# Convolution taps moved from GpSimd to VectorE and TensorE, and the layer norm behind them rearranged

## The edit

The taps on TensorE become 12, 12, 12 and 20 per tile; GpSimd and ScalarE make none but the one with the bias, and VectorE makes the rest: 18, 18, 18 and 10 per tile instead of 16, 16, 11 and 10. The mean's product takes each of the last two tiles when it is ready. TensorE sums each tile of squares by itself instead of sums of two made by GpSimd. w_hi and w_lo of one unit of pw2 are made ahead of the centring. The counts and widths of the idle matmuls change.

```diff
-TAPS_PE = [12, 12, 16, 16]
-TAPS_POOL = [2, 2, 3, 4]
+TAPS_PE = [12, 12, 12, 20]
...
@@ gpsimd
-            def add_taps(k):
-                pool.wait_ge(last_tap, k + 1)
-                for j in range(TAPS_POOL[k // 2]):
-                    no = pool_taps(k) + j
-                    pool.wait_ge(tap_product, no + 1)
-                    if j:
-                        pool.wait_ge(pool_tap, no)
-                    pool.tensor_tensor(T(cv, k), T(cv, k), sq_buf[no % 2], ALU.add).then_inc(pool_tap, 1)
-
...
-                add_taps(2 * p)
-                add_taps(2 * p + 1)
             add_tile(KD - 4)
             add_tile(KD - 3)
 
-            for p in range(KD // 2):
-                pool.wait_ge(sq_ready, SQ0["ln_var"] + 2 * p + 2)
-                pool.tensor_tensor(ln_sq_buf(2 * p), ln_sq_buf(2 * p), ln_sq_buf(2 * p + 1), ALU.add)\
-                    .then_inc(sum_added, 1)
@@ scalar
-                for j in range(TAPS_POOL[k // 2]):
-                    tap = CONV_W - 2 - j
-                    no = pool_taps(k) + j
-                    if no >= 2:
-
-                        act.wait_ge(pool_tap, no - 1)
-                    act.activation(sq_buf[no % 2], u_pad[:, k * UW + tap:k * UW + tap + SEQ], ACT.Copy,
-                                   scale=col("w_dw", k * CONV_W + tap)).then_inc(tap_product, 1)
...
+            w_hi_of(UNIT0["pw2"] + AHEAD, (UNIT0["pw2"] + AHEAD) % RING)
             load_sqrt(STAT_NO["ln_var"])
             act.wait_ge(mean_done, 1)
             for k in range(KD):
                 act.wait_ge(cen_ready, k + 1)
                 act.activation(ln_sq_buf(k), T(cv, k), ACT.Square, scale=float(D) ** -0.5).then_inc(sq_ready, 1)
-            w_hi_of(UNIT0["pw2"] + AHEAD, (UNIT0["pw2"] + AHEAD) % RING)
@@ tensor
             pe.wait_ge(out_read, TILE0["pw2"])
-            run_idle(0, 4)
+            run_idle(0, 2)
             pe.wait_ge(mean_add, KD - 2)
             pe.matmul(bank[4][:, :], cst[:, MEAN:MEAN + P], ssum[:, :], start=True, stop=False)
-            pe.wait_ge(cv_ready, KD)
-            pe.matmul(bank[4][:, :], cst[:, MEAN:MEAN + P], T(cv, KD - 2), start=False, stop=False)
-            pe.matmul(bank[4][:, :], cst[:, MEAN:MEAN + P], T(cv, KD - 1), start=False, stop=True)\
-                .then_inc(mean_done, 1)
+            for k in (KD - 2, KD - 1):
+                pe.wait_ge(cv_ready, k + 1)
+                last = pe.matmul(bank[4][:, :], cst[:, MEAN:MEAN + P], T(cv, k), start=False, stop=(k == KD - 1))
+            last.then_inc(mean_done, 1)
             run_idle(0, 2)
-            for p in range(KD // 2):
-                if p:
-                    run_idle(0, 1, P)
-                pe.wait_ge(sum_added, ADD0["ln_var"] + p + 1)
+            for k in range(KD):
+                pe.wait_ge(sq_ready, SQ0["ln_var"] + k + 1)
                 for b in range(NB):
-                    last = pe.matmul(bank[5][:, b:b + 1], T(ln_sq_buf(2 * p), b, P), cst[:, ONES:ONES + 1],
-                                     start=(p == 0 and b == 0), stop=(p == KD // 2 - 1 and b == NB - 1),
+                    last = pe.matmul(bank[5][:, b:b + 1], T(ln_sq_buf(k), b, P), cst[:, ONES:ONES + 1],
+                                     start=(k == 0 and b == 0), stop=(k == KD - 1 and b == NB - 1),
                                      skip_group_check=True)
+                if k in (1, 3, 5):
+                    run_idle(0, 1, 192)
             last.then_inc(stat_done, 1)
+            run_idle(0, 1, 256)
             spread("ln_var")
-            run_idle(0, 4)
+            run_idle(0, 1)
             tiles("pw2", 8, a_hi, a_lo, "conv")
@@ vector
             def taps_dve(p):
-                return CONV_W - 1 - TAPS_POOL[p] - TAPS_PE[p]
+                return CONV_W - 1 - TAPS_PE[p]
...
                     if q < 2:
-                        dve.wait_ge(pool_tap, pool_taps(c + 1))
+                        dve.wait_ge(last_tap, c + 1)
...
             add_pe_taps(KD // 2 - 1)
+            lo_ahead(UNIT0["pw2"])
 
             dve.wait_ge(mean_done, 1)
             for k in range(KD):
                 dve.tensor_tensor(T(cv, k), T(cv, k), bank[4][:, :], ALU.subtract).then_inc(cen_ready, 1)
-            lo_ahead(UNIT0["pw2"])
             take_r("ln_var")
```

More of the change, by code:

```diff
@@ L110 @@
     _s = _s + _n
-    if _name not in IN_M:
-        _a += max(_n - 2, 0) if _name != "ln_var" else KD // 2
+    if _name not in IN_M and _name != "ln_var":
+        _a += max(_n - 2, 0)
 R_NO = {name: i for i, name in enumerate(n for n, _ in STATS if "post" not in n and n != "ln_var")}
@@ L357, in program @@
         last_tap = sem("last_tap")
-        tap_product = sem("tap_product")
-        pool_tap = sem("pool_tap")
         dw_tap = sem("dw_tap")
@@ L443, in conv_step @@
             return first, taps
-        def pool_taps(c):
-            return sum(TAPS_POOL[k // 2] for k in range(c))
         def conv_bank(c):
```

## The computation

```python
def conformer_conv(h, w_pw1, b_pw1, w_dw, b_dw, ln_g, ln_b, w_pw2, b_pw2):
    u = h @ w_pw1 + b_pw1
    a, gate = jnp.split(u, 2, axis=-1)
    u = a * jax.nn.sigmoid(gate)
    u = jnp.pad(u, ((0, 0), (CONV_WIDTH - 1, 0), (0, 0)))
    u = lax.conv_general_dilated(u, w_dw[:, None, :], window_strides=(1,), padding='VALID',
                                 dimension_numbers=('NWC', 'WIO', 'NWC'),
                                 feature_group_count=D_MODEL) + b_dw
    u = jax.nn.silu(layer_norm(u, ln_g, ln_b))
    return u @ w_pw2 + b_pw2
```

## Baseline

| what | us |
|---|---|
| median of 3 runs | 1840.61 |
| the profiled execution, its own time / its span | 1840.78 / 1839.0 |
| busy in the span: PE, DVE, ACT, POOL | 1776.8, 988.1, 632.8, 228.8 |
| 704 to 747: PE, DVE, POOL busy of 43.00 | 40.36, 43.00, 11.36 |
| 802 to 810: PE, DVE busy of 8.00 | 5.62, 6.42 |
| mean granted clock 810 to 816, 816 to 822, 822 to 827, 827 to 840 | 1.00, 0.64, 0.75, 1.00 |
| POOL additions of taps (L567), 22 of them, mean | 1.568 |
| DVE adds the last bank of taps to cv (L1985 x2) | 807.25 to 808.53 |

### One profiled run, no edit

The page is one execution under the profiler, slowest core; times in us unless marked ns, Lnnn a source line. Parts: engine busy times, 40 slices in busy tenths (PEclk is TensorE's granted clock), DMA queues, the critical chain, the costliest instruction groups (busy, mean ns, idle before and its releaser), DMA issues.

```text
span 1839.0 us, 22032 instructions
## 1 busy us (share of the span) xinstructions
PE 1776.8 (97%) x8104; PEld 1440.8 (78%) x8104; DVE 988.1 (54%) x1299; ACT 632.8 (34%) x928; POOL 228.8 (12%) x200
## 2 busy tenths in 40 slices
PE   6999999999999999989999999999989999999997
PEld 5777878878888787768788888877767788888885
DVE  4566346663664379984743244236685564234433
ACT  4345234441343343434432122224264442212220
POOL 2100011110010122311120011000000111001111
PEclk9999899999999999999999999999999999999998
DMA  5212023333223223222133322321210223323321
GB/s 181 84 46 76 17 82 110 94 114 101 91 91 103 69 81 92 91 82 81 58 114 93 101 92 92 101 93 46 92 46 1 92 77 97 101 91 97 97 80 46
DMA packets 43844, 156.05 MB, mean 85 GB/s; under 512 B 4864, under 2 KB 4992, under 8 KB 43776
## 3 DMA queue, kind: packets, MB, share of 16 engines
q1 hardware_dynamic: 43632, 154.19, 26.1%
q10 hardware_dynamic: 144, 0.92, 0.1%
HBM read 153.00 MB, written 2.10 MB: 84 GB/s over the span
## 4 chain that ended last, share of the span: by engine, by line
PE 76%; DVE 13%; ACT 5%; issue 4%; POOL 0%; DMA 0%; ACTq 0%; DVEq 0%; POOLq 0%; SPq 0%
PE bank L1035 22%; PE bank L1036 21%; PE bank L1037 21%; DVE cv L1977 4%; DVE w_lo L1672 3%; PE bank L1170 1%; PE bank L1176 1%; PE bank L1171 1%; ACT w_hi L631 1%; ACT w_hi L621 1%; DVE tmp L1903 1%; PE bank L1076 1%; PE bank L1246 1%; PE bank L1112 1%; PE bank L1275 1%
## 5 line engine op out<-in xcount | busy, mean ns | idle before, releaser
L1672 DVE TENSOR_TENSOR w_lo<-w_raw,w_hi 128x1024 fp32r<-128x1024 f32 x283 | 367.3, 1300 | 311.6 <-ACT w_hi L621 188.6
L1035 PE MATMUL bank<-a_hi,w_hi 128*128 128x512 f32 x1156 | 462.4, 400 | 28.1 <-DVE w_lo L1672 20.1
L1036 PE MATMUL bank<-a_lo,w_hi 128*128 128x512 f32 x1156 | 458.3, 396 | 0.0
L1037 PE MATMUL bank<-a_hi,w_lo 128*128 128x512 f32 x1156 | 454.8, 393 | 0.0
L1035 PEld LDWEIGHTS bank<-a_hi,w_hi 128*128 128x128 f32 x1156 | 219.7, 190 | 86.1 <-issue 21.4
L1036 PE MATMUL bank<-g_lo,w_hi 128*128 128x512 f32 x688 | 270.9, 394 | 0.0
L1035 PE MATMUL bank<-g_hi,w_hi 128*128 128x512 f32 x688 | 269.4, 392 | 1.4 <-DVE w_lo L1672 1.4
L1037 PE MATMUL bank<-g_hi,w_lo 128*128 128x512 f32 x688 | 267.5, 389 | 0.0
L1037 PEld LDWEIGHTS bank<-a_hi,w_lo 128*128 128x128 f32 x1156 | 219.5, 190 | 49.4
L1036 PEld LDWEIGHTS bank<-a_lo,w_hi 128*128 128x128 f32 x1156 | 219.9, 190 | 45.5 <-issue 1.0
L621 ACT ACTIVATE w_hi<-w_raw 128x1024 fp32r<-128x1024 f32 x167 | 173.6, 1049 | 167.8 <-PE bank L1037 162.6
(11 more groups left out here) (290 smaller groups left out, 2038.1 us busy)
## 6 DMA issues: line engine op xcount, KB each, us to landing
w_raw<-in_stream SPq DMA_DIRECT2D x283, 512.0 KB, 3.5
h<-in_xT SPq DMA_DIRECT2D x8, 256.0 KB, 6.6
out<-h SPq DMA_DIRECT2D x8, 256.0 KB, 2.1
cst_b<-in_consts SPq DMA_DIRECT2D x1, 896.0 KB, 9.4
cst_b<-in_consts ACTq DMA_DIRECT2D x1, 896.0 KB, 4.5
cols<-in_vectors SPq DMA_DIRECT2D x1, 289.0 KB, 2.9
cst<-in_consts SPq DMA_DIRECT2D x1, 257.0 KB, 8.2
w_al<-in_w_alpha SPq DMA_DIRECT2D x1, 128.0 KB, 9.9
```

The lines of the kernel that those rows point to most:

```text
L1035: pe.matmul(out, w0, x0, start=start, stop=False, skip_group_check=loose)
L1036: pe.matmul(out, w0, x1, start=False, stop=False, skip_group_check=loose)
L1037: return pe.matmul(out, w1, x0, start=False, stop=stop, skip_group_check=loose)
L1672: dve.tensor_tensor(w_lo[slot][:, :], w_raw[slot][:, :], f(w_hi[slot][:, :]), ALU.subtract)\
```

## Measured

About level: a run takes 0.39% less time than it did.

The changed kernel took 1832.60 us (median of 5 runs, 1831.21 to 1835.75) against 1840.99 us before (5 runs): 8.4 us less, ratio 0.9961 with a 95% interval of 0.995 to 0.9972. Its profiled execution took 1832.1 us with a span of 1830.3 us.

The account below looks back on a forecast made before the run. The prediction took VectorE to keep pace with TensorE in the convolution and the work behind to be TensorE-bound, keeping the gain. Its terms, -7.0 + 1.8 - 1.6 = -6.8 us, gave 1834 us, range 1831 to 1838.

Parts of the forecast that it names:

- VectorE keeps pace, and the wait for w_lo goes: Convolution: a stage of 36 taps takes VectorE 38 us against TensorE's 38.5; last tap ends at 799.2 instead of 801.7 us.
- Centring 7.0 us sooner: End of the taps: two idle matmuls and three mean products, 5 x 0.87 us; centring near 803.6 instead of 810.61 us.
- The sums of squares, +1.8 us: Layer norm: eight groups of column sums instead of four; scale 0.4 us later at full clock, 3.5 if it falls; 1.8 taken.
- pw2 1.6 us sooner behind its scale: Product after the layer norm: with one idle matmul left instead of four it follows its operand, 1.6 us sooner.
- The other side: Convolution: VectorE's taps stay at 0.92 us without GpSimd, centring some 20 us later, 1859 us; slower given 0.05.

## Review

### Why the prediction was right, and which steps missed

**The main cause.** The change made the kernel 8.4 us faster (1840.99 to 1832.60 us) because GpSimd no longer adds beside VectorE in the convolution, so that VectorE keeps pace with TensorE and ends with it. The prediction said 6.8 us and 1834 us, with that cause. The proof is in two runs. The kernel before with GpSimd's 22 additions left out, VectorE's 106 taps kept, took 1833.20 us, and VectorE's taps went from 917 to 785 ns. The changed kernel with 22 such additions put in on scratch data, for which nothing waits, took 1854.88 us, and VectorE's taps went from 777 to 921 ns; so it is the work beside VectorE that slows it, and not a wait for GpSimd's result. With the taps redistributed alone the kernel took 1834.44 us, not to be told from the whole change; with the mean and layer norm changed alone 1843.93 us, slower than before. TensorE itself gets no more taps: with 12, 12, 16 and 16 per tile of a pair before and 12, 12, 12 and 20 after it makes 56 either way, and all 22 of GpSimd's go to VectorE.

How GpSimd slows VectorE is seen in single rows. A tap reads u_pad and cv, both in SBUF. In the kernel before, five taps beside three additions took 6.52 us, where five with GpSimd quiet took 3.39 us:

```profile
732.19 6.52 DVE L1977 SCALAR_TENSOR_TENSOR cv<-u_pad,cols,cv 128x512 f32<-128x512 f32 x5
...
733.26 4.90 POOL L567 TENSOR_TENSOR cv<-cv,tmp 128x512 f32<-128x512 f32 x3 [9.65 <-ACT tmp L868]
```

The Trainium skill, in "SBUF — State Buffer", section "SBUF: two separate sides", says that VectorE and GpSimd share one pair of ports under an exclusive lock, also for a VectorE operation with two SBUF inputs against a GpSimd operation that reads SBUF. By that rule these taps and additions would hold each other up, and the trace agrees; that it is a lock, no run here shows.

**VectorE keeps pace, and the wait for w_lo goes: right.** The prediction priced a stage of 36 taps at 38 us for VectorE against 38.5 us for TensorE. TensorE waited for nothing from 640 to 830 us in the changed kernel, and its last tap ended, counted from where VectorE reads the first bank of pw1, 3.4 us sooner (2.5 predicted).

**Centring 7.0 us sooner: right.** Measured 8.2 us, or 7.8 us without the 0.4 us by which this execution was ahead before the convolution began. Two idle matmuls and three products stood between the last tap and centring, as the prediction had it, 802.40 - 797.91 = 4.5 us.

**The sums of squares, +1.8 us: missed.** TensorE was to make eight groups of column sums in place of four. The prediction gave 0.4 us more at the full clock and 3.5 us with a fall, and took 1.8 between. From centring to scale the changed kernel took 17.19 us against 11.60 us, 5.6 us more. The half clock accounts for most of it: at a mean clock of 0.63 against 0.80 it cost 17.19 x 0.37 = 6.4 us against 11.60 x 0.20 = 2.3 us, 4.1 us more. The clock fell 4.5 us after centring began and stayed at half for the rest, so five of the eight groups of four sums took 1.7 us instead of the 0.91 us priced (the record of the last one at the full clock has 0.95). The term had let only the last groups fall, because before only the last of four did. With the pairs summed on GpSimd again the stretch took 13.65 us at nearly the same clock, so 3.5 of the 5.6 us belong to the number of groups; the other 2.1 us came with a clock that fell earlier than before although the groups were four again, and why it did is open. With the three idle matmuls between the sums widened from 192 to 512 columns the clock fell as well, and the stretch took 17.45 us.

**pw2 1.6 us sooner behind its scale: too small.** It was 2.8 us. The prediction said that pw2 would follow its operand; 1.6 us is about what is left if it waits for the low part of the first tile too, made by 825.05 us before. In the trace it begins with the matmuls that need the high part alone. The kernel before, then the changed one:

```profile
821.97 4.86 PE L1076 MATMUL bank<-cst 128*128 128x512 f32 x8
...
823.00 0.72 ACT L901 ACTIVATE a_hi<-cv,cols 128x512 fp32r<-128x512 f32 x1 [1.65 <-DVE cv L2023]
```

```profile
820.37 0.72 ACT L871 ACTIVATE a_hi<-cv,cols 128x512 fp32r<-128x512 f32 x1 [1.77 <-DVE cv L1994]
...
821.74 0.69 DVE L1659 TENSOR_TENSOR a_lo<-m,a_hi 128x512 fp32r<-128x512 f32 x1 [0.74 <-ACT m L872]
```

Before, the high part was ready at 823.72 us and pw2 started at 826.27 us, behind four idle matmuls of which some ran at the half clock (4.86 us, against 3.59 us for four at the full clock). In the changed kernel, with one of the four left, the high part was ready at 821.09 us and pw2 started at 821.14 us.

**The sum held in part by chance.** The two misses above, the sums of squares and pw2, would have made the kernel 2.6 us slower than predicted (5.6 against 1.8 us, less 1.2 for pw2). They were made good by 0.8 us at centring, the 0.4 us ahead of the convolution, and 3.3 us in the last thousand microseconds, where nothing was changed and the prediction had no term: the execution before ran twice at half the clock there, at about 1289 and 1412 us, 1.7 us lost each time, and the one after did not. When pw2 ran, the changed kernel was 5.4 us ahead of the one before, 5.0 us without the 0.4 us from ahead of the convolution. With the taps redistributed alone, matched at the same records, it was 4.5 us: the rearranged mean and layer norm gave at centring and in front of pw2 about what they took in the sums. The medians differ by 8.4 us and not by 5.0, which speaks against a lead of the profiled execution alone. Whether the change brings it about is open: the profiled executions with the taps redistributed alone and with the wider idle matmuls had no such stretch behind pw2 either, those with GpSimd's additions left out and with GpSimd busy on scratch data had one. With the pair sums back on GpSimd there were two again, one at another place. No run here shows a rule.

**The other side.** The way the prediction named to a slower kernel, taps that stay at 0.92 us and 1859 us in all, did not happen, but the changed kernel with GpSimd kept busy on scratch data is nearly that case: 0.921 us and 1854.88 us.

### What to carry to other kernels

Where VectorE and GpSimd work beside each other on operands from SBUF, price an operation handed to GpSimd by what it takes from VectorE as well: here an addition of 1.56 us on GpSimd cost VectorE's taps 0.64 us in the kernel before (106 x 0.132 us over 22 additions) and 0.84 us beside the changed kernel, about as much as the tap of 0.74 us that it spared. With the low parts that VectorE also makes from two operands in SBUF (the 30 of weights took 1301 against 1231 ns, the 8 of activations 956 against 685 ns with the additions left out), the estimate for the kernel before is (14.0 + 4.3) / 22 = 0.83 us, more than the tap. Ask of an engine that runs near the pace of the bound engine where its delay is collected: here once through weights that came late, and once at the end of the stage, 6.8 us that nothing overlapped. And count what one-column matmuls on TensorE cost before they replace an idle engine's additions: here each brought a weight load of 128x128, and four more groups of them made the stretch 3.5 us longer, at half the clock for the most part. Putting the additions back left the whole time within the noise, 1831.41 against 1832.60 us.

### What the runs showed of the hardware that was not expected

In the changed kernel TensorE's records show it busy without a gap while the clock stood at half. Two stretches in the columns of above:

```profile
802.00:810.00 8.00, 8.00 (x45) 6.71 (x44) 4.87 (x8) 4.75 (x8) 0.00 (x0) 0.81 0.20 68
810.00:816.00 6.00, 6.00 (x28) 6.00 (x29) 0.00 (x0) 0.00 (x0) 0.00 (x0) 0.50 0.00 0
```

From 806.97 to about 820.6 us it made one-column matmuls, each behind a weight load of 128x128, with idle matmuls of 192 columns between; the clock was at 1.2 GHz throughout. It was back at 2.4 GHz before pw2 began. So a row of records without a gap does not tell which of the two levels is granted. The Trainium skill, in "TensorE: Matmul & The Clock Gate", section "What's actually happening", puts it that "the default state is throttled, and activity releases the throttle". Taken by busy time alone, the rows do not bear that out here: PE was busy 8.00 of 8.00 us from 802 us on, and the clock fell.

A later half-clock stretch can appear or vanish in unchanged code: they stood at 864 and 1281 us with the pair sums back, 1289 and 1412 us in the kernel before, none in the profiled execution of the changed kernel. With the pair sums back, a stretch that was 3.5 us shorter was worth 0.5 us of span.
